# Rows of 400 words instead of 386 in the two split activation tensors of a diffusion backbone step

### What is the reference?

```python
def _layer(x, cond, lp, ctx, rope):
    sh1, sc1, g1, sh2, sc2, g2 = _modulation(cond, lp['w_ada'], lp['b_ada'])
    h = _rmsnorm(x, lp['norm1_w']) * (1 + sc1) + sh1
    u = h @ lp['w_in']
    ...                                     # SSD, retention and latent attention on u
    mix = jnp.concatenate([y_ssd.astype(x.dtype), y_ret.astype(x.dtype), y_mla.astype(x.dtype)], axis=-1)
    x = x + g1 * (mix @ lp['w_out'])
    h2 = _rmsnorm(x, lp['norm2_w']) * (1 + sc2) + sh2
    a, gt = jnp.split(h2 @ lp['ffn_w1'], 2, axis=-1)
    x = x + g2 * ((jax.nn.silu(a) * gt) @ lp['ffn_w2'])
```

### What was edited?

A constant ROW = 400 replaces TB = 386 as the row length in the allocation of h_hi and h_lo, and in that of the two scratch views sq_b and sq_c which share their place. 386 words are 1544 bytes, 24 x 64 + 8; 400 words are 1600 bytes, 25 x 64. All instructions read and write as many elements as before (the width TB of a matmul stays 386); 14 words a tile stay unused, and what is allocated behind the tensors moves up by 896 bytes.

```diff
@@ -49,6 +49,7 @@
 TB = T + 2
+ROW = 400
@@ -280,8 +281,8 @@
         with ExitStack() as place:
-            sq_b, sq_c = (sb(n, [P, KD, TB], F32, place)[:, KW2:KD, 0:T] for n in ("sq_b", "sq_c"))
-        h_hi, h_lo = sb("h_hi", [P, KD, TB], F32R), sb("h_lo", [P, KD, TB], F32R)
+            sq_b, sq_c = (sb(n, [P, KD, ROW], F32, place)[:, KW2:KD, 0:T] for n in ("sq_b", "sq_c"))
+        h_hi, h_lo = sb("h_hi", [P, KD, ROW], F32R), sb("h_lo", [P, KD, ROW], F32R)
```

### Where does the old version spend its time?

How to read it: one execution, slowest core, us unless ns; L and a number is a source line. 1 busy time by engine, 2 the same in 40 slices (tenths; PEclk the granted TensorE clock), 3 DMA queues, 4 the chain that set the end, 5 groups by cost and what they waited for, 6 DMA issues and landing times.

```text
span 1023.6 us, 15786 instructions
## 1 busy us (share of the span) xinstructions
PE 992.7 (97%) x6264; PEld 913.7 (89%) x6264; DVE 729.3 (71%) x1243; ACT 449.3 (44%) x730; POOL 102.0 (10%) x99
## 2 busy tenths in 40 slices
PE   8999999999999999999999999999999999999995
PEld 4798894789999999999999889567999999999995
DVE  5697878878888879657678887896888555553333
ACT  3466556455333333343335665544643333333321
POOL 0003333003000000000001332300200000000100
PEclk9999999999999999999999999999999999999998
DMA  9842246225554555354442234541544333323331
GB/s 383 353 182 97 89 160 233 106 84 219 187 207 162 201 203 187 107 186 169 159 166 84 72 123 166 172 166 42 206 165 164 124 124 123 123 85 119 136 113 62
DMA packets 30681, 158.79 MB, mean 155 GB/s; under 512 B 3424, under 2 KB 4384, under 8 KB 20128
## 3 DMA queue, kind: packets, MB, share of 16 engines
q1 hardware_dynamic: 28896, 145.96, 39.4%
q10 hardware_dynamic: 1728, 12.06, 2.8%
HBM read 155.48 MB, written 2.52 MB: 154 GB/s over the span
## 4 chain that ended last, share of the span: by engine, by line
PE 86%; DVE 6%; ACT 3%; DMA 3%; issue 1%; POOL 0%; SPq 0%; DVEq 0%; POOLq 0%; ACTq 0%
PE ps L518 25%; PE ps L520 25%; PE ps L519 25%; DMA adas<-wada_dram 3%; DVE wlo L1412 1%; PE ps L547 1%; PE ps L605 1%; ACT whi L1088 1%; PE ps L981 1%; PE ps L960 1%; PE ps L779 1%; PE ps L859 1%; PE ps L969 0%; PE ps L564 0%; PE ps L806 0%
## 5 line engine op out<-in xcount | busy, mean ns | idle before, releaser
L518 PE MATMUL ps<-h_hi,whi 128*128 128x386 f32 (+1 forms) x1104 | 379.3, 344 | 3.2 <-DVE wlo L1412 2.1
L520 PE MATMUL ps<-h_hi,wlo 128*128 128x386 f32 (+1 forms) x1104 | 374.8, 339 | 0.0
L519 PE MATMUL ps<-h_lo,whi 128*128 128x386 f32 (+1 forms) x1104 | 373.3, 338 | 0.0
L1412 DVE TENSOR_TENSOR wlo<-stage,whi 128x2048 fp32r<-128x2048 f32 (+2 forms) x106 | 219.5, 2071 | 104.0 <-ACT whi L1088 103.0
L1088 ACT ACTIVATE whi<-stage 128x2048 fp32r<-128x2048 f32 (+2 forms) x106 | 184.3, 1738 | 210.4 <-PE ps L520 210.1
L518 PEld LDWEIGHTS ps<-h_hi,whi 128*128 128x128 f32 x1104 | 208.5, 189 | 10.3 <-issue 8.6
L519 PEld LDWEIGHTS ps<-h_lo,whi 128*128 128x128 f32 x1104 | 208.7, 189 | 0.3
L520 PEld LDWEIGHTS ps<-h_hi,wlo 128*128 128x128 f32 x1104 | 207.5, 188 | 0.0
L518 PE MATMUL ps<-hid_hi,whi 128*128 128x384 f32 x352 | 118.4, 336 | 0.0
L520 PE MATMUL ps<-hid_hi,wlo 128*128 128x384 f32 x352 | 118.3, 336 | 0.0
L519 PE MATMUL ps<-hid_lo,whi 128*128 128x384 f32 x352 | 118.3, 336 | 0.0
(11 more groups left out here) (304 smaller groups left out, 1157.0 us busy)
## 6 DMA issues: line engine op xcount, KB each, us to landing
stage<-wf_dram SPq DMA_DIRECT2D x44, 1024.0 KB, 4.8
adas<-wada_dram SPq DMA_DIRECT2D x80, 512.0 KB, 5.8
stage<-wf_dram SPq DMA_DIRECT2D x32, 704.0 KB, 4.1
stage<-win_dram SPq DMA_DIRECT2D x18, 1024.0 KB, 4.8
stage<-wout_dram SPq DMA_DIRECT2D x8, 1024.0 KB, 6.0
adaf<-wada_dram ACTq DMA_DIRECT2D x6, 1024.0 KB, 15.3
small<-small_dram SPq DMA_DIRECT2D x2, 1202.5 KB, 10.5
stage<-win_dram ACTq DMA_DIRECT2D x2, 1024.0 KB, 13.5
```

Source lines behind the costliest of these rows:

```text
L518: mm(out, ah, bh, start=(k == 0), stop=False)
L519: mm(out, ah, bl, start=False, stop=False)
L520: return mm(out, al, bh, start=False, stop=(k == n - 1))
L1412: tt(wlo[:, g % 2, 0:width], stage[:, g % 2, 0:width], whi[:, g % 2, 0:width].bitcast(F32), ALU.subtract)\
```

### How fast was the old version?

| what | value |
|---|---|
| time, median of 3 runs | 1025.58 us (1025.17 to 1025.81) |
| span of the profiled execution | 1023.6 us |
| PE (TensorE matmul) busy | 992.7 us, 97% |
| PEld (TensorE weight load) busy | 913.7 us, 89% |
| DVE (VectorE) busy | 729.3 us, 71% |
| ACT (ScalarE) busy | 449.3 us, 44% |
| the chain that ended last | PE 86%, DVE 6%, ACT 3%, DMA 3% |
| granted TensorE clock | full speed in nearly every slice |

### Faster or slower?

The kernel needs nearly the same time, 0.40% more.

The kernel with rows of 400 words takes 1029.48 us (median; 1028.29 to 1030.87) against 1025.58 us before, a ratio of 1.0040 with a 95% interval of 1.0029 to 1.0050. It is slower by 3.9 us; the profiled spans, 1023.6 and 1027.6 us, differ by 4.0 us.

A forecast was written before the change was run, and what follows sets the result against it. TensorE's end-to-end matmuls on h were taken to set the time; 0 to 1 us from pitch plus some tenths at phase boundaries were summed to 1 to 2 us less, giving 1024.0 us, range 1017.0 to 1026.5.

The forecast's parts named there:

- What bounds it: Where the change acts: TensorE sets the time, matmuls on h lie end to end; each nanosecond of pitch is worth 3.1 us.
- If every tile becomes like tile 0, hardly anything is won: 386-column matmuls on h: aligned tile 0 already takes 176.7 ns, so aligning all tiles wins 0 to 0.3 ns, 0 to 1 us.
- some tenths: Phase boundaries: the few 384-wide matmuls on h and ScalarE's and VectorE's writes of h add some tenths to the gain.
- Tiles 2 to 5 are slow because they lie farthest from a multiple of 64: 386-column matmuls on h: tiles 2 to 5, called farthest from a multiple of 64, take 178.3 ns, so offset matters somewhat.
- The count of 64-byte pieces: Reads of h: 1,544 bytes touch 25 pieces at every one of these offsets, 1,536 aligned bytes 24; supports hardly any gain.
- The way to the slower end: 386-column matmuls: uniform alignment makes reads meet weight loads at one place, all tiles take 178.3 ns, 1030.5 us; slower 0.09.

### Why was the prediction wrong, and what the change does?

**The main cause.** The change makes each back-to-back matmul of 386 columns on h 1.4 ns dearer, 177.1 to 178.5 ns from start to start; over 3,112 of them that is 4.4 us, and the kernel went from 1025.58 to 1029.48 us, slower by 3.9. The extra comes from the combination of where a stream of h and where the weights lie in SBUF. Rows of 386 words put the eight tiles of h at eight different places within 64 bytes, rows of 400 words put all of them at the same one, and for rows of 400 the weight buffers, 32 bytes past a multiple of 64, stand at the dearest of the eight places that were measured (178.4 ns; the others 175.5 to 178.0). Three runs show that the addresses do it and no side effect: chains of matmuls with the two layouts and no other engine at work gave the same 177.0 and 178.4 ns; rows of 400 with 32 bytes of padding before the weights took 1025.11 us (177.0 ns); and rows of 400 with the weights 40 bytes further on took 1023.02 us (175.7 ns). Sharing one place is not enough for the loss, though: in the chains rows of 448 and of 512 words, whose tiles and weights stand at the same places within 64 bytes as after the change, took 176.7 ns. That rows of 386 average over eight prices while rows of 400 repeat one is therefore an argument that fits rows of 400, not a rule that is shown.

**What bounds it: right.** The prediction said that TensorE sets the time, that the matmuls on h lie end to end, and that a nanosecond of pitch is worth 3.1 us. The 1.4 ns that the traces show gave 4.4 us in those matmuls and 4.0 us in the span; the output projection took 0.2 us less and all other TensorE work and waiting together 0.4 us less.

**"If every tile becomes like tile 0, hardly anything is won": the step that failed.** The prediction took the pitch of tile 0, aligned already, as the price of an aligned tile, 176.7 ns. But a price does not belong to a tile. After the change tile 0, with the same own start, cost 0.54 us / 3 = 180 ns in the same stage, and over 168 matmuls on it in each trace the mean rose from 176.8 to 178.7 ns. In a chain that reads one aligned tile over and over, with the weights where they were before the change, a matmul costs 179.9 ns, the dearest of the eight starts 8 bytes apart; which tiles are read around a matmul and where its weights lie enter its price. So the forecast of 1 to 2 us less had the wrong sign: it should have been 1.4 ns x 3,112 = 4.4 us more. Its sum was also loose in itself: it added 0 to 1 us for the pitch and "some tenths" for the rest, which gives at most about 1.5 us and not 2.

**Tiles 2 to 5 are slow because they lie farthest from a multiple of 64: a pattern read with the wrong reason.** The prediction had 178.3 ns for these tiles and put it down to their offset. The differences between tiles were real, and chains without any other engine repeat them. But tile 6 is no nearer to a multiple of 64 than tile 2 (16 bytes each), and the prediction's own rows give it and tile 7 together 1.05 us / 6 = 175.0 ns. The reason of the differences is not the distance from a multiple of 64: with the rows at 386 and the weights moved by 32 bytes the mean was 177.4 ns, with 48 bytes 176.1, and a single aligned tile read over and over was the worst. On the mean of eight places of the weights rows of 386 and of 400 cost the same, 177.3 and 177.0 ns. Alignment of h by itself has no worth that these runs show; the change drew one number out of the 175.5 to 178.9 ns that rows of 400 had over all places of the weights.

**The count of 64-byte pieces: not the rule either.** It said that 1,544 bytes touch 25 pieces at every offset, and so the cost is even. 384 columns, whose aligned bytes touch 24 pieces, cost 176.6 ns from an aligned tile and 173.3 ns from one 8 bytes off, which touches 25.

**The way to the slower end: near, in part by luck, and given too little.** It said that uniform alignment could make each stream meet the weight load at the same place, so that all tiles take the 178.3 ns of the slow ones, 1030.5 us. Measured were 178.5 ns and 1029.48 us. That the weights' place matters is borne out; that a uniform layout must cost what the slow tiles did is not, since uniform rows of 448 words had 176.7 ns, and rows of 400 with the weights 40 bytes on 175.5. It had a chance of 0.09, and the range stopped at 1026.5 us. The trace before could have given it more: pitches of one kind of matmul from 173 to 183 ns, repeating tile by tile, were a sign that the cost depends on more than a tile's own start, and then one cannot say from one layout which way a uniform one will fall.

**Beside two pages.** The Trainium skill's page "TensorE: Matmul & The Clock Gate", in "Step-by-step: what each phase is for", says that TensorE has separate SBUF reads for the streamed operand and for the weight load, and that loading the next weights takes no read bandwidth from the running matmul. That is not the whole of it here: moving only the weights, by 40 bytes, changed the pitch of the same streams from 178.4 to 175.5 ns. The Trainium skill's page "SBUF — State Buffer", in "Operand start alignment", asks for a start at a multiple of the element size, 4 bytes for float32, and says that this is about legality and not speed. These runs fit that: every layout tried keeps to it, and their speeds differ all the same, with none of them favoured for being at a multiple of 64 bytes.

**What stays open.** Why one pair of places costs more than another inside TensorE's reads, and why longer rows, which change the distances from tile to tile and from the high to the low part, change it. A trace gives a hint: after the change 1,534 of 3,065 back-to-back matmuls of 386 columns on the 128-column weights have exactly 180 ns to the next start and only 15 more than that, where before 253 had 180 and 366 had more. If the bytes of the weight load were all of it, weight tiles of 32 columns should have freed both layouts; rows of 400 still had 177.8 ns and rows of 386 176.1. And with the weights at their cheapest place 1.6 us of the gain were lost in other stages, and were not traced further.

### What carries over to other kernels?

When a kernel is a stream of matmuls end to end, compare the pitch from start to start, not the listed duration, with that of a stretch of the same kernel that has another layout; here 173.3 ns beside 177.1 ns showed up to 4 ns a matmul in plain sight, of which two more columns explain 0.8. Don't expect a rounder address to win it: a padding can land on a dear layout as well as on a cheap one, so measure the layouts in chains alone, with the real addresses of both operands, and put the weights and the stream where the pair is cheap. Such chains gave the pitch of the matmuls on h in the whole kernel to within about 0.5 ns in each of the six layouts that were run both ways.

### What did the runs show of the hardware?

- The pitch of the same fp32r matmul with 386 columns lay between 175.5 and 179.9 ns, by nothing but the addresses of its operands, at a fully granted clock (1.00, the 2.4 GHz level).
- For rows of 400 words the place of the weights counts within 64 bytes: moving them by whole multiples of 64 changed the pitch by at most 0.6 ns, moving them by 40 bytes by 2.9 ns. For rows of 386 words whole multiples of 64 changed it by up to 1.3 ns.
- The length of the rows counts too: with every tile at a multiple of 64 bytes and the weights 32 bytes past one, rows of 400, 416, 448 and 512 words had 178.4, 177.7, 176.7 and 176.7 ns.
- Read over and over from one aligned tile, 384 and 388 columns cost the same, 176.6 ns, 386 columns cost more than both, 179.9, 400 columns 183.3 and 416 columns 193.2 ns: the cost is not monotonic in the width.
- Moving the weights and everything behind them by 896 bytes, with the rows as before, made the kernel 0.2% faster (ratio 0.9981, 0.9971 to 0.9991). A difference of this size between two kernels can be the addresses alone.
